# Nine weight tiles into other buffers, and every expert row into the ring

### What does this kernel compute?

```python
def peer_ffn(h, w_query, sub_keys, expert_u, expert_v):
    ...
        qry = (h_blk @ w_query).reshape(tb, PEER_HEADS, 2, PEER_DQH)
        sc = jnp.einsum('thpd,hpkd->thpk', qry, sub_keys).astype(jnp.float32)
        s1, i1 = lax.top_k(sc[:, :, 0], kk)
        s2, i2 = lax.top_k(sc[:, :, 1], kk)
        cand = (s1[..., :, None] + s2[..., None, :]).reshape(tb, PEER_HEADS, kk * kk)
        ...
        top, sel = lax.top_k(cand, kk)
        eidx = jnp.take_along_axis(cidx, sel, axis=-1)
        gate = jax.nn.softmax(top, axis=-1)
        u = expert_u[eidx]
        v = expert_v[eidx]
        act = jax.nn.gelu(jnp.einsum('td,thkd->thk', h_blk, u).astype(jnp.float32))
        return jnp.einsum('thk,thkd->td', (gate * act).astype(v.dtype), v)

def hybrid_layer(...):
    h = rms_norm(x, norm_mix)
    proj = h @ w_in
    ...
    x = x + mixed @ w_out
    x = x + peer_ffn(rms_norm(x, norm_ffn), w_query, sub_keys, expert_u, expert_v)
```

### What was edited?

The ring now carries the first 71 tiles (up to SK0). The last nine, WQ1 and SK1, go into buffers that the mixers leave: five go into parts 2, 3, 6, 0 and 1 of shared, one into vn, two into parts 4 and 5 of shared and one into sqk. SyncE issues them between the ring's loads, behind tile 50 (two), tile 57 (one), tile 61 (three) and tile 64 (three), each time after a wait for the last use of the buffers. They share one semaphore, and TensorE waits at the first of them for all nine. All eight gather buffers now are ring slots 0 to 15, and no gather waits for anything but its chosen rows and, from the ninth on, its buffer.

```diff
+N_RING = N_TILES - N_WQH - 1
...
-ARENA_SLOTS = 4
 GSLOTS = 8
 EARLY_PAIRS = 4
...
         shared = sb("shared", [P, 8192])
-        gslot = [shared[:, 2048 * j:2048 * j + 2048] for j in range(ARENA_SLOTS)]
-        gslot += [ring[:, 2 * j:2 * j + 2, :].rearrange("p a c -> p (a c)") for j in range(GSLOTS - ARENA_SLOTS)]
+        gslot = [ring[:, 2 * j:2 * j + 2, :].rearrange("p a c -> p (a c)") for j in range(GSLOTS)]
...
+        late = [shared[:, 1024 * j:1024 * j + 1024] for j in (2, 3, 6, 0, 1)] + [vn.rearrange("p i c -> p (i c)")] \
+            + [shared[:, 1024 * j:1024 * j + 1024] for j in (4, 5)] + [sqk.rearrange("p q t -> p (q t)")]
...
         def slot(n):
-            return ring[:, n % NSLOT, :]
+            return ring[:, n % NSLOT, :] if n < N_RING else late[n - N_RING]
...
-            for n in range(N_TILES):
+            def late_tile(n):
+                sp.dma_start(slot(N_RING + n), stream[N_RING + n]).then_inc(sem("late_in"), 16)
+
+            for n in range(N_RING):
                 if n >= NSLOT:
 
                     sp.wait_ge(sem("tiles_used"), n - NSLOT + 1)
                 sp.dma_start(slot(n), stream[n]).then_inc(sem(f"slot{n % NSLOT}_in"), 16)
+                if n == 50:
+
+                    sp.wait_ge(sem("tt_done"), 4)
+                    late_tile(0)
+                    late_tile(1)
+                elif n == 57:
+
+                    sp.wait_ge(sem("own_done"), 1)
+                    late_tile(2)
+                elif n == 61:
+
+                    sp.wait_ge(sem("tiles_used"), TILE["CV", 1] + 1)
+                    for m in (3, 4, 5):
+                        late_tile(m)
+                elif n == 64:
+
+                    sp.wait_ge(sem("tiles_used"), TILE["MERGE", N_MERGE - 1] + 1)
+                    sp.wait_ge(sem("pT_done"), G)
+                    for m in (6, 7, 8):
+                        late_tile(m)
...
             def arrived(n):
-                pe.wait_ge(sem(f"slot{n % NSLOT}_in"), 16 * (n // NSLOT + 1))
+                if n < N_RING:
+                    pe.wait_ge(sem(f"slot{n % NSLOT}_in"), 16 * (n // NSLOT + 1))
+                else:
+                    pe.wait_ge(sem("late_in"), 16 * (N_TILES - N_RING))
                 return slot(n)
...
-            pool.wait_ge(sem("mix_ready"), 2)
             for n in range(N_PAIRS):
-                if n == ARENA_SLOTS:
-
-                    pool.wait_ge(sem("tiles_used"), N_TILES)
                 pool.wait_ge(sem("rows_chosen"), n // 8 + 1)
```

### What did one profiled run look like?

How to read it: one execution, slowest core, us unless ns; L and a number is a source line. 1 busy time by engine, 2 the same in 40 slices (tenths; PEclk the granted TensorE clock), 3 DMA queues, 4 the chain that set the end, 5 groups by cost and what they waited for, 6 DMA issues and landing times.

```text
span 277.4 us, 5615 instructions; the slowest of 8 cores (268.6 to 277.4 us)
## 1 busy us (share of the span) xinstructions
PE 189.1 (68%) x2327; PEld 119.1 (43%) x2327; DVE 141.8 (51%) x435; ACT 60.0 (22%) x153; POOL 73.7 (27%) x88
## 2 busy tenths in 40 slices
PE   7397999799949999999898866531065433334333
PEld 5276888666837768887564431200010000000001
DVE  0608896585550742234212167449886444544462
ACT  2411428001014110412813330411211000000003
POOL 1415013401412103420000005481068444454000
PEclk9779899959988999999959977555555555555555
DMA  6999999975721979674989999999999999999970
GB/s 91 346 316 344 341 340 305 292 217 195 263 79 47 319 240 351 228 268 156 343 214 307 327 321 344 345 338 343 344 341 338 312 338 327 334 339 351 373 314 19
DMA packets 17897, 78.72 MB, mean 284 GB/s; under 512 B 2173, under 2 KB 2581, under 8 KB 13904
## 3 DMA queue, kind: packets, MB, share of 16 engines
q1 hardware_dynamic: 12192, 43.06, 47.0%
q0 software_dynamic: 5152, 34.57, 36.1%
q10 hardware_dynamic: 528, 0.73, 1.1%
HBM read 78.22 MB, written 0.14 MB: 282 GB/s over the span
## 4 chain that ended last, share of the span: by engine, by line
PE 49%; DMA 28%; DVE 9%; issue 8%; ACT 2%; POOL 2%; SPq 1%; POOLq 0%; DVEq 0%; ACTq 0%
PE ps L318 47%; DMA ring<-in_experts,choice 20%; DMA shared<-in_experts,choice 5%; DMA ring<-in_stream 3%; DVE vb L1292 2%; DVE kd L1008 2%; POOL shared L1506 1%; PE ps L441 1%; SPq L304 1%; POOL ring L1506 1%; DVE La L1355 0%; ACT L903 0%; ACT choice L966 0%; DVE choice L1310 0%; DVE choice L1306 0%
## 5 line engine op out<-in xcount | busy, mean ns | idle before, releaser
L318 PE MATMUL ps<-shared,ring 128*128 128x256 f32 x192 | 50.4, 423 | 4.3 <-DMA ring<-in_stream 4.3
L318 PEld LDWEIGHTS ps<-shared,ring 128*128 128x128 f32 x192 | 40.6, 216 | 12.9 <-DMA ring<-in_stream 4.7
L318 PE MATMUL ps<-ring,La 128*32 128x256 f32 x128 | 17.3, 634 | 35.1 <-DVE La L1355 35.1
L1506 POOL DMA_INDIRECT shared<-in_experts,choice x16 | 20.0, 1250 | 58.5 <-DVE choice L1299 46.9
L318 PE MATMUL ps<-shared,La 128*32 128x256 f32 x128 | 17.3, 634 | 25.4 <-DVE La L1355 25.4
L1506 POOL DMA_INDIRECT ring<-in_experts,choice x15 | 20.8, 1388 | 31.2 <-PE ps L318 29.4
L1371 DVE CUSTOM_DVE_ANT_0 TTf<-shared,TTf 128x1024 f32<-128x1024 f32 x16 | 19.6, 1225 | 15.7 <-DMA shared<-in_experts,choice 15.7
L318 PE MATMUL ps<-ring,shared 128*32 128x256 f32 (+3 forms) x384 | 27.6, 341 | 0.0
L1371 DVE CUSTOM_DVE_ANT_0 TTf<-ring,TTf 128x1024 f32<-128x1024 f32 x16 | 19.6, 1224 | 12.8 <-DMA ring<-in_experts,choice 12.8
L318 PEld LDWEIGHTS ps<-ring,La 128*32 128x32 f32 x128 | 3.2, 140 | 49.1 <-DVE La L1355 49.1
L966 ACT ACTIVATE choice<-choice 128x1 f32<-128x1 f32 x32 | 6.5, 203 | 75.3 <-DVE choice L1371 75.3
(11 more groups left out here) (338 smaller groups left out, 295.0 us busy)
## 6 DMA issues: line engine op xcount, KB each, us to landing
ring<-in_stream SPq DMA_DIRECT2D x80, 512.0 KB, 8.2
shared<-in_x SPq DMA_DIRECT2D x4, 256.0 KB, 7.2
rowc<-in_rowp POOLq DMA_DIRECT2D x1, 448.0 KB, 9.8
cst<-in_consts ACTq DMA_DIRECT2D x1, 444.0 KB, 10.8
ring<-in_experts,choice POOLq DMA_INDIRECT x17, 16.9
BTrev<-bias_scratch POOLq DMA_DIRECT2D x4, 64.0 KB, 4.4
shared<-in_experts,choice POOLq DMA_INDIRECT x16, 19.1
msk<-in_masks POOLq DMA_DIRECT2D x1, 144.0 KB, 8.4
```

Of the source, the lines that this page charges most:

```text
L318: return pe.matmul(o, lhsT, rhs, start=start, stop=stop, skip_group_check=True)
L1506: pool.indirect_dma_start(gslot[n % GSLOTS], None, experts, bass.IndirectOffsetOnAxis(ap=eidx[:, n:n + 1], axis=0))\
```

### How long did it take before?

| | before |
|---|---|
| median of 3 runs | 283.68 us (282.34 to 286.96) |
| profiled execution, its own time | 279.19 us |
| its span, slowest core (all cores) | 277.4 us (268.6 to 277.4) |
| PE, DVE, ACT, POOL busy | 68%, 51%, 22%, 27% |
| DMA | 78.72 MB, mean 284 GB/s |
| hardware queue of the weight tiles | 43.06 MB, 47.0% of 16 engines' span |
| software queue of the gathers | 34.57 MB, 36.1% |
| weight tile, issue to landing (median of 80; longest) | 8.2 us; 25.6 us |
| gather, issue to landing (median) | 16.9 us into the ring, 19.1 us into shared |

### What was expected?

DMA engines were taken to bound the kernel from about 145 us on. Filled idle time, choosing and the first gather's start summed to -6.5 + 5.9 + 1.0 = +0.4 us: likeliest 284.0 us, 279.5 to 288.0 at 8 in 10.

### What happened to the run time?

Change in run time: +2.2%.

The kernel with the change takes 288.15 us (median of 4 runs, 285.87 to 290.31) beside 283.01 us for the kernel before (median of 4, 281.18 to 286.96): a ratio of 1.022, 95% interval 1.016 to 1.029. The ratio compares undisturbed executions only, because in some executions the cores of one die run longer at a lower clock, so it is not the quotient of the two medians. It is slower; whether by more than 2%, this interval leaves open. The profiled execution took 287.75 us, against 279.19 us before; its slowest core spans 286.0 us and the eight cores 278.6 to 286.0 us.

What follows compares the result with a forecast made beforehand.

Steps and rivals of the forecast that it cites:

- The kernel is bound by its DMA engines from 145 us on: From about 145 us to the end: DMA engines 94% busy, then fully busy at 335 GB/s; the change leaves every byte in place.
- The late tiles fill 6.5 us of idle DMA time: Ahead of the gathers, 118 to 155 us: nine late tiles fill idle DMA time, ending the weight stream at about 167.2 us.
- The first scores come 6.4 us later: First key tile, now last in the stream: TensorE used it at 160.8 us and now waits until about 167.2 us.
- The engines idle for 5.9 us of choosing and about 1 us for the first gather: Between the stream's end and the gathers: 5.9 us from key tile use to first gather, about one more until it moves.
- Starting eight gathers at once instead of four wins nothing: At the start of the gathers: queuing eight wins nothing, as the DMA engines were already full from 166 us on.
- The slower way, fewer idle gaps filled and 287.6 us: Strongest slower case: late tiles fill only 3 us, first gather starts near 176.6 us, kernel ends near 287.6 us.

### Why was the prediction wrong?

It forecast next to no change, 284.0 us and at most 288.0: 6.5 us won by filling idle DMA time, 6.9 us lost in a new gap. The kernel took 288.15 us, a ratio of 1.022 (1.016 to 1.029), and 1.031 when it was measured again. The mechanism is the one that the prediction described, but both of its terms were mis-sized, and the gain turned into a loss: 3.0 us were won and 10.9 us lost in the gap, and slower gathers behind it, which the prediction had left out, cost another 1.7 us. The nine tiles of the second query group are loaded ahead of the last tiles of the first group and of its keys, so the first keys are the last thing in the stream. While the expert rows are chosen from their scores nothing is left to load, and the DMA engines, which bound the kernel, stand still for 11.4 us (median of the cores; 0.5 us before). With three of the nine tiles moved behind the keys the hole was 7.0 us and the ratio 1.012, with six 2.4 us and 0.993; with all nine behind, issued at their old times and each waited for by itself, it was 0.5 us and 1.0005. Buffers and gathers were those of the change in all of them.

Point by point:

- *The kernel is bound by its DMA engines from 145 us on, and the bytes stay.* Right. The two traces both move 78.72 MB, and the amount moved by 200 us (56.5 MB before, 53.4 after) gives 9.3 us at 335 GB/s, where the median of the cores' spans rose by 9.9 us.
- *The late tiles fill 6.5 us of idle DMA time.* Mis-sized: 3.0 us. The changed kernel had moved 1.0 MB more by 150 us (mean of the cores). The figures behind the 6.5 us were read on the slowest core, which idled 11.7 us between 100 and 154 us before the change; the other seven idled 5.1 to 8.5 us, and the median of the eight was 7.1 us. After the change 2.8 to 4.9 us were left, 3.9 us in the median. Less that, there were about 8 us to fill on the core that was read, and 1 to 5 us on the others.
- *The first scores come 6.4 us later.* Mis-sized for the same reason: the median went from 154.9 to 165.8 us, 10.9 us later. The core that was read had the latest scores of all eight before (160.8 us; the others 150.1 to 157.5 us). From one slowest core to the other it was 6.9 us, and that this is near 6.4 is partly luck: the tiles ended at 165.5 us instead of the 167.2 forecast, and 2.2 us that had been left out came on top.
- *The engines idle for 5.9 us of choosing and about 1 us for the first gather.* This is the step that failed even on the slowest core, which the prediction had read: 6.9 us were forecast and about 10.5 us came. It has three parts on the slowest core after the change. The loads of the weight tiles end at 165.5 us and the scores start at 167.7 us, as the last tile of the query group has to be used, copied, transposed and copied again (2.2 us, which the prediction left out by starting its count at the scores). From the scores to the first gather it is 5.7 us, as forecast. From the first gather's start at 173.4 us to the first bytes at about 176.0 us it is 2.6 us, in which GpSimd's instruction itself takes 1.06 us; over the cores that was 1.4 to 2.9 us, mean 2.0, twice the 1 us that was allowed, for which no trace had been read. The Trainium skill, in "DMA: Bandwidth & Descriptors", section "Latency and other measured facts", gives about 1 us to the first byte of a transfer issued from GpSimd; the trace shows more for these gathers.
- *Left out:* the first 20 us of gathers behind the hole run slower. From 180 to 200 us the mean of the cores is 310 GB/s, against 338 before, which is 20 x 28 / 338 = 1.7 us. With only four gathers queued instead of eight it was as slow (290 and 315 GB/s at 180 to 190 us, against 289 and 308), so the depth of the queue is not the reason. The cause was not found.
- The sum from measured terms: -3.0 + (11.4 - 0.5) + 1.7 = 9.6 us, against 9.9 us between the medians of the cores' spans and 8.6 us between the times of the two profiled executions. The second measurement's ratio of 1.031 is 8.7 us; the first one's, 1.022, is about 6 us, and what made it smaller is not shown.
- *Starting eight gathers at once instead of four wins nothing.* Right: with the old wait put back into the changed kernel, so that four gathers start first, the ratio to the kernel before was 1.029 (1.023 to 1.035), against 1.031 (1.024 to 1.038) for the changed kernel.
- *The slower way, fewer idle gaps filled and 287.6 us.* That only 3 us are filled came true, and 287.6 us lies beside the measured 288.15 us, but the latter is in part luck. It is a loss of 3.9 us, where the two profiled executions are 8.6 us apart; it had the first gather start at 176.6 us, where it started at 173.4 us; and it left the gap at 6.9 us. It had no chance of its own: 1.4% slower falls under the 0.74 for a time within 2%, and slower by more than 2% had 0.13. With the median idle time of the eight cores in place of the slowest core's, a gain near 3 us would have been the middle of the forecast.

The whole account needs that tiles issued earlier come in earlier. After the change, the last five tiles of the first query group were used at 158.3, 160.1, 161.6, 163.9 and 165.2 us, each behind a DMA wait: about one tile per 1.7 us. With three tiles fewer ahead of the first keys their scores came 4.4 us earlier, with six fewer 9.3 us, near the 4.7 and 9.4 us that three and six tiles take at 1.56 us each. The same page of the Trainium skill, section "Queues, rings and completion order", says that each DMA engine takes the descriptors of one queue in order. By that rule a tile issued earlier than it is needed delays every one behind it, and these traces agree.

A second fault of the change is hidden by the first. All nine tiles share one semaphore, so TensorE waits for the last before it uses the first. In the changed kernel that costs nothing, as they come in ahead of the first keys. With all nine moved behind the first keys, TensorE waited 13.2 us on the slowest core, the first pairs came late, all eight gather buffers were full during the second choice, and the DMA engines had a share of only 0.74 and 0.78 at 200 to 210 us: 281.2 us, a ratio of 1.010. With one wait for each tile, and the tiles issued when the kernel before issues them, it was 278.6 us, 1.0005. The last tile had come no later in the first of these two (172.5 us, against 172.7 us in the kernel before), so it is the shared wait that costs.

### What carries over to other kernels?

Where transfers bound a kernel, filling an idle gap by loading something early is worth only the gap that is filled, and costs whatever the tiles pushed back hold up; look for the tile from which the next large transfers are computed, and keep enough other loads behind it to cover that computation. Here that was 10.5 us, so six to seven tiles of 1.56 us, and the kernel with six behind it was the only one faster than before (ratio 0.993); six with a wait for each tile was not tried. Read the idle time and the start of the critical stage on all cores: the slowest core alone gave twice the gain (6.5 against 3.0 us) and three fifths of the delay (6.4 against 10.9 us).

### What did the runs show of the hardware that was not expected?

- Between GpSimd's start on the first gather (128 rows of 8 KB) and the first bytes on idle DMA engines 1.4 to 2.9 us went by, over the eight cores.
- Behind the hole the gathers moved 289 to 321 GB/s (mean of the cores, 180 to 200 us) while the DMA share was 0.99; from 200 to 220 us it was 337 to 339. With three of the nine tiles behind the first keys and a hole of 7.0 us it was 315 to 326 from 175 to 195 us, and with all nine behind, each waited for by itself, and no hole it was 315 to 337 from 180 to 200 us. So at a busy share of 0.99 the rate was still 8% lower on average behind the long hole than in the kernel before (310 against 338). The cause stays open.
- With eight gathers queued, ScalarE's copy of the second query group began at 181 to 186 us on cores 0 to 3, 8.3 to 9.5 us behind the start of TensorE's last matmuls of that group; on cores 4 to 7 it began at 173 to 177 us, 1.1 to 1.2 us behind them. With four queued it was 174 to 177 us on cores 0 to 3, 2.5 to 4.0 us behind, so the delay shrank but stayed. What ScalarE waited for is not named by the trace, and it cost no DMA time here, as the buffers were still filling. On the slowest core of the changed kernel the chain of waits has (start, length, what):

```profile
171.60 14.09 another core or an unknown queue
```
